# Modulation in blocks of 512 columns, and the first convolution product in pieces inside the attention

## What was changed

The modulation works in blocks of 512 columns, each fetched as two halves of 512 rows (4 blocks at the start, 4 in the convolution, 16 in the merge). The product cc becomes 16 pieces of 12 matmuls, two in each of the attention's steps 1 to 8, in PSUM bank 7; the attention's own output, which changed between banks 6 and 7, keeps bank 6. ScalarE copies out each half. The ring brings both cc chunks ahead of ch and cb, and GpSimd splits the first of them ahead of the wait for the stored values and the band loads. Half of the constants, and the parameters, are loaded once the first modulation weights are in. The gate values are taken out of PSUM between the two halves of the query's rotation. Two runs of filler products (7 and 2, results unused) stand around the turn of the routing positions.

```diff
+AB = 512
+NCV = 8
+ADA_CONV = (1, 0) * 4
+ADA_MERGE = (1, 1, 0) * 8
...
-            for n in range(ADA_FIRST):
-                if n == ADA_FIRST // 2:
+            for n in range(2 * ADA_FIRST):
+                if n == 6:
                     load(0, R_MQ, rows_of(w_in[0, :, :], C_MQ))
-                sp.dma_start(ada_head[:, n, :].rearrange("p (k n) -> p k n", n=CC),
-                             rows_of(ada_w[0, :, :], CC * ADA_ALL[n][1])).then_inc(ada_head_landed[n], 16)
+                kh = n % 2
+                sp.dma_start(ada_head[:, n, :].rearrange("p (k n) -> p k n", n=AB),
+                             rows_of(ada_w[0, 512 * kh:512 * (kh + 1), :], AB * ADA_ALL[n // 2][1], AB))\
+                    .then_inc(ada_head_landed[n], 16)
...
+                if l == 0:
+                    pool.wait_ge(ada_head_landed[2 * ADA_FIRST - 1], 16)
+                    pool.dma_start(cst[:, K_COS:NCONST], const[:, K_COS:NCONST]).then_inc(params_in.sem, 16)
                 pool.dma_start(par[:, :], prm[l, :, NADA:]).then_inc(params_in.sem, 16)
...
+                split(l, R_CONV, 1)
                 pool.wait_ge(*nv_stored[0].at(l, 3))
...
                 band_load(1)
-                split(l, R_CONV)
+                split(l, R_CONV + 1, 1)
...
             def ada_later(n):
-                a = n - ADA_FIRST
                 free_unit(0, U_ADA[n])
-                pe.wait_ge(ada_landed[a % 2], (a // 2 + 1) * 16)
-                ada_rows(n, ada_slot[:, a % 2, :].rearrange("p (k n) -> p k n", n=CC))
+                for kh in range(2):
+                    pe.wait_ge(ada_landed[kh], (n - ADA_FIRST + 1) * 16)
+                    ada_rows(n, kh, ada_slot[:, kh, :].rearrange("p (k n) -> p k n", n=AB))
...
                     if a == 0 and g == 0:
-                        if nb >= 2:
-                            pe.wait_ge(*att_scaled.at(l, nb - 1))
+                        if nb:
+                            pe.wait_ge(*att_scaled.at(l, nb))
...
+                def conv_piece(s, part):
+
+                    if not 1 <= s <= 2 * KB:
+                        return
+                    i, half = (s - 1) // 2, (s - 1) % 2
+                    if part == 0:
+                        if i % 2 == 0 and half == 0:
+                            cc_w[:] = split_chunk(l, R_CONV + i // 2)[1:]
+                        if s > 1:
+                            pe.wait_ge(*emptied(l, U_CC + s - 2))
+                    hi, lo = cc_w
+                    at, f = slice(half * HALF, (half + 1) * HALF), slice(i % 2 * P, (i % 2 + 1) * P)
+                    for k in range(4 * part, 4 * part + 4):
+                        for n, (w, a) in enumerate(((hi, h_hi), (hi, h_lo), (lo, h_hi))):
+                            last = pe.matmul(ps[:, 7, 0:HALF], w[:, k, f], a[:, k, at],
+                                             start=(k == 0 and n == 0), stop=(k == KD - 1 and n == 2))
+                    if part == 1:
+                        last.then_inc(unit_full.sem, 1)
...
                     if s + 2 < 10:
                         scores(s + 2)
+                    conv_piece(s, 0)
                     weigh(s, 0)
                     turn(s, 2)
                     weigh(s, 1)
                     turn(s, 3)
+                    conv_piece(s, 1)
                     weigh(s, 2)
                     weigh(s, 3)
...
+                keep_busy(7)
                 pe.wait_ge(*pos_ready.at(l, 1))
...
                 last.then_inc(posT_ps.sem, 1)
+                keep_busy(2)
+
+            def keep_busy(n):
+
+                for _ in range(n):
+                    pe.matmul(ps[:, 7, :], ones, cst[:, K_ID:K_ID + 512], start=True, stop=True)
...
-            def ada_load(n):
+            def ada_load(n, kh):
...
             def ada_copy(n):
-                act.wait_ge(ada_ps, n + 1)
-                if n >= 2:
+
+                for kh in range(2):
+                    act.wait_ge(ada_ps, 2 * n + kh + 1)
+                    if ADA_FIRST <= n < len(ADA_ALL) - 1:
+                        ada_load(n + 1, kh)
...
-                rope(l, 0, mq, rot_q)
+                rope(l, 0, mq, rot_q, range(2))
+                gate_values(l)
+                rope(l, 0, mq, rot_q, range(2, HM))
                 gate_rows(l)
```

More of the change, by code:

```diff
@@ L70 @@
 CC = CHUNK // KD
-ADA_CHUNKS = 6 * D // CC
-ADA_FIRST = 2 * D // CC
-ADA_LATER = [(0, c) for c in range(ADA_FIRST, ADA_CHUNKS)] + [(1, c) for c in range(ADA_CHUNKS)]
+AB = 512
+ADA_BLOCKS = 6 * D // AB
+ADA_FIRST = 2 * D // AB
+ADA_LATER = [(0, c) for c in range(ADA_FIRST, ADA_BLOCKS)] + [(1, c) for c in range(ADA_BLOCKS)]
 ADA_ALL = [(0, (c + ADA_FIRST // 2) % ADA_FIRST) for c in range(ADA_FIRST)] + ADA_LATER
@@ L91 @@
 RING_LAYER = R_EXP + FFN_CHUNKS
-assert ADA_FIRST == 2 * NSLOT and FFN_CHUNKS % NW == 0
+assert FFN_CHUNKS % NW == 0
 GATHER_BANK = (2, 3, 4, 2, 5, 6, 2, 5)
@@ L116, in ada_conv, with ada_merge @@
     return range(first, first + ADA_CONV[v])
-def ada_of(i):
-    return ADA_FIRST + sum(ADA_CONV) + i
-assert ada_of(3 * KD - 1) == len(ADA_ALL) - 1
+def ada_merge(i):
+    first = ADA_FIRST + sum(ADA_CONV) + sum(ADA_MERGE[:i])
+    return range(first, first + ADA_MERGE[i])
+assert ADA_FIRST + sum(ADA_CONV) + sum(ADA_MERGE) == len(ADA_ALL)
 class Signal:
@@ L244, in mod_row @@
             if n < ADA_FIRST:
-                return view(17700 + n % 2 * CC, CC)
-            return rstd[:, n % 2 * CC:(n % 2 + 1) * CC]
-        ada_head = view(0, ADA_FIRST, CHUNK)
+                return view(17700 + n % 2 * AB, AB)
+            return rstd[:, 0:AB]
+        ada_head = view(0, 2 * ADA_FIRST, CHUNK)
         ada_slot = view(7040, 2, CHUNK)
@@ L273, in step_program @@
         c0x = view(W_AT + 5120, 8, VX)
-        assert ADA_FIRST * CHUNK <= W_AT + 5120 and W_AT + 5120 + 8 * VX <= 17700
+        assert 2 * ADA_FIRST * CHUNK <= W_AT + 5120 and W_AT + 5120 + 8 * VX <= 17700
         nums = [view(ROWS_AT + 4 * T, 8, VX), view(W_AT + 5120 + 8 * VX, 8, VX)]
@@ L296, in step_program, with cc_half @@
         assert NA_C + 2560 <= Y_TOP - KB * T
-        cc_t = view(0, KB, T)
+        cc_spaces = (cst[:, K_COS:K_COS + 3 * HALF], par[:, Q_BV:Q_BV + 3 * HALF], view(NA_C + 1536, 3 * HALF))
+        def cc_half(i, half):
+            at = (half if i < 3 else 2) * HALF
+            return cc_spaces[i if i < 3 else half][:, at:at + HALF]
         u_pad = view(2560, T + 4)
@@ L345, in step_program @@
         consts_set = semaphore("consts_set")
-        params_in = signal("params_in", 4, 16)
-        ada_head_landed = [semaphore(f"ada_head{n}_landed") for n in range(ADA_FIRST)]
+        params_in = signal("params_in", 5, 16)
+        ada_head_landed = [semaphore(f"ada_head{n}_landed") for n in range(2 * ADA_FIRST)]
         ada_landed = [semaphore(f"ada{b}_landed") for b in range(2)]
@@ L497, in step_program @@
         U_NV = unit("dve", NTILE)
+        U_CC = unit("act", 2 * KB)
         U_CV, U_GATE, U_ADA, U_Y = [], [], {}, []
-        for v in range(3 * KB):
-            U_CV.append(unit("act" if v % 6 < 2 else "dve", 1))
+        for v in range(NCV):
+            U_CV.append(unit("dve", 1))
             for n in ada_conv(v):
@@ L504, in step_program @@
             U_GATE.append(unit("act", 1))
-            U_ADA[ada_of(i)] = unit("ada", 1)
+            for n in ada_merge(i):
+                U_ADA[n] = unit("ada", 1)
             U_Y.append(unit("dve", 1))
@@ L509, in u_conv @@
         def u_conv(i, b):
-            return U_CV[6 * (i // 2) + 2 * b + i % 2]
+            return U_CV[4 * (i // 2) + 2 * (b - 1) + i % 2]
         act_before = [sum(1 for k in units[:u] if k == "act") for u in range(len(units) + 1)]
@@ L534, in step_program @@
         for n in range(6):
-            ends[R_CONV + n] = U_CV[2 * n + 1]
+            ends[R_CONV + n] = U_CC + 4 * n + 3 if n < 2 else U_CV[2 * (n - 2) + 1]
         for g in range(12):
@@ L551, in emptied @@
             return dve_emptied.at(l, dve_before[u] + 1)
-        HEAD_BANKS = (0, 4, 0, 4, 0, 2, 4, 6)
+        HEAD_BANKS = (0, 4, 6, 4)
         def ada_bank(n):
@@ L652, in _ @@
                 for j in range(2):
-                    for b, c in enumerate((C_CC, C_CH, C_CB)):
-                        load(l, R_CONV + 3 * j + b, rows_of(win_l, c + CC * j))
+                    load(l, R_CONV + j, rows_of(win_l, C_CC + CC * j))
+                for j in range(2):
+                    for b, c in enumerate((C_CH, C_CB)):
+                        load(l, R_CONV + 2 + 2 * j + b, rows_of(win_l, c + CC * j))
                 for b, w in enumerate((w_pa, w_pb, w_pc)):
@@ L904, in turn_heads, with ada_rows @@
                     last.then_inc(unit_full.sem, 1)
[L906 to L911, removed]
+            def ada_rows(n, kh, w):
+                for kk in range(4):
+                    g = 32 * kk
+                    last = pe.matmul(ps[g:g + 32, ada_bank(n), :], silu_c[:, 4 * kh + kk, :], w[:, kk, :],
+                                     start=(kh == 0), stop=(kh == 1))
```

(140 more changed lines are left out.)

11 lines of the change are left out of this document (5 added, 6 removed).

## The program it belongs to

```python
sh1, sc1, gt1, sh2, sc2, gt2 = modulation(c, ada_w[l], ada_b[l])   # silu(c) @ ada_w + ada_b, 6 x 1024 columns
h = rmsnorm(x, norm1_g[l]) * (1 + sc1) + sh1
p = h @ w_in + b_in          # mq, mk, mv, mo, gates, cb, cc, ch, nq, nk, nv, gt
y_ml = ...                   # bidirectional mLSTM of mq, mk (rotated), mv
y_cv = cb * short_conv(cc * ch, cv_w)            # 512 channels, three taps
y_na = na_latent(nq, nk, nv, ctx_k, ctx_v, rpb)  # window attention, 8 heads x 64
merged = g0 * (y_ml @ w_pa) + g1 * (y_cv @ w_pb) + g2 * (y_na @ w_pc)
x = x + gt1 * (merged @ w_o)
x = x + gt2 * expert_choice_ffn(rmsnorm(x, norm2_g[l]) * (1 + sc2) + sh2, ...)
```

## Where the time went without the edit

| | before |
|---|---|
| median of 3 runs | 3081.14 us (3080.69 to 3086.83) |
| the profiled execution | 3084.54 us, span 3082.8 us, mean granted clock 0.963 |
| busy: PE, DVE, ACT, POOL | 94%, 58%, 45%, 18% of the span |
| chain that ended last | PE 80%, DMA 6%, DVE 6%, issue 3%, ACT 3% |
| transfers of ada_w, 1 MB each, issue to landing | 15.6 us (the 8 at the start), 5.4 us (the other 40) |

### Profiler output for the unedited kernel

How to read it: one execution, slowest core, us unless ns; L and a number is a source line. 1 busy time by engine, 2 the same in 40 slices (tenths; PEclk the granted TensorE clock), 3 DMA queues, 4 the chain that set the end, 5 groups by cost and what they waited for, 6 DMA issues and landing times.

```text
span 3082.8 us, 42181 instructions
## 1 busy us (share of the span) xinstructions
PE 2909.2 (94%) x17534; PEld 2379.0 (77%) x17534; DVE 1800.7 (58%) x2079; ACT 1374.3 (45%) x1775; POOL 539.5 (18%) x214
## 2 busy tenths in 40 slices
PE   5999988999988999999989999899999799999998
PEld 4979877899886676767669698899999567676665
DVE  3650334334437989898976503351242698989897
ACT  3053320111127777677761533211110677777775
POOL 2314313232320000000024143142332100000000
PEclk9989989999998999999999899899999899999999
DMA  9423447456436989898985234231443398989896
GB/s 258 85 42 68 100 119 185 143 147 163 111 117 210 348 275 343 284 343 282 346 265 96 28 69 98 61 69 42 82 83 117 121 344 292 342 290 343 300 331 237
DMA packets 358127, 583.90 MB, mean 189 GB/s; under 512 B 14192, under 2 KB 147312, under 8 KB 357808
## 3 DMA queue, kind: packets, MB, share of 16 engines
q1 hardware_dynamic: 295408, 500.21, 55.0%
q10 hardware_dynamic: 54368, 60.73, 6.3%
q0 software_dynamic: 8160, 20.26, 2.0%
HBM read 567.49 MB, written 9.45 MB: 187 GB/s over the span
## 4 chain that ended last, share of the span: by engine, by line
PE 80%; DMA 6%; DVE 6%; issue 3%; ACT 3%; DVEq 1%; SPq 1%; ACTq 0%; POOL 0%; POOLq 0%
PE ps L842 27%; PE ps L1323 9%; PE ps L1326 9%; PE ps L1331 9%; PE ps L806 6%; PE ps L886 3%; DMA ring<-w_down 2%; PE ps L1240 2%; PE ps L1104 1%; DVE w_lo L2286 1%; PE ps L1021 1%; PE ps L868 1%; SPq L640 1%; PE ps L910 1%; PE ps L1005 1%
## 5 line engine op out<-in xcount | busy, mean ns | idle before, releaser
L2286 DVE TENSOR_TENSOR w_lo<-ring,w_hi 128x2048 fp32r<-128x2048 f32 x256 | 583.9, 2287 | 98.6 <-ACT w_hi L1450 97.7
L842 PE MATMUL ps<-h_hi,w_hi 128*128 128x320 f32 x1760 | 551.7, 313 | 13.8 <-DVE arena L1855 5.7
L842 PE MATMUL ps<-h_lo,w_hi 128*128 128x320 f32 x1760 | 547.3, 311 | 0.0
L842 PE MATMUL ps<-h_hi,w_lo 128*128 128x320 f32 x1760 | 547.1, 311 | 0.0
L1450 ACT ACTIVATE w_hi<-ring 128x2048 fp32r<-128x2048 f32 x256 | 487.0, 1910 | 77.6 <-DMA ring<-w_up 25.3
L682 POOL CAST w_hi<-ring 128x2048 fp32r<-128x2048 f32 (+1 forms) x74 | 139.6, 1887 | 1540.7 <-PE ps L1331 644.9
L1513 ACT ACTIVATE arena<-ps,par 128x640 f32<-128x640 f32 x88 | 69.7, 794 | 673.3 <-PE ps L842 659.8
L842 PEld LDWEIGHTS ps<-h_hi,w_hi 128*128 128x128 f32 x1760 | 333.6, 190 | 22.2 <-issue 12.1
L684 POOL TENSOR_TENSOR w_lo<-ring,w_hi 128x2048 fp32r<-128x2048 f32 (+1 forms) x74 | 342.1, 4623 | 27.9 <-issue 27.4
L842 PEld LDWEIGHTS ps<-h_lo,w_hi 128*128 128x128 f32 x1760 | 333.8, 190 | 0.0
L842 PEld LDWEIGHTS ps<-h_hi,w_lo 128*128 128x128 f32 x1760 | 333.4, 189 | 0.0
(11 more groups left out here) (318 smaller groups left out, 5333.8 us busy)
## 6 DMA issues: line engine op xcount, KB each, us to landing
ring<-w_gate SPq DMA_DIRECT2D x128, 1024.0 KB, 6.2
ring<-w_up SPq DMA_DIRECT2D x128, 1024.0 KB, 6.1
ring<-w_down SPq DMA_DIRECT2D x128, 1024.0 KB, 7.1
ring<-w_in SPq DMA_DIRECT2D x64, 1024.0 KB, 13.4
arena<-ada_w ACTq DMA_DIRECT2D x40, 1024.0 KB, 5.4
arena<-ada_w SPq DMA_DIRECT2D x8, 1024.0 KB, 15.6
arena<-biasT ACTq DMA_DIRECT2D x16, 512.0 KB, 7.0
ring<-w_o SPq DMA_DIRECT2D x8, 1024.0 KB, 15.4
```

What stands on the lines that cost most here:

```text
L842: last = pe.matmul(ps[:, bank(u) + half, 0:HALF], w[:, k, f0:f0 + P], a[:, k, at], start=(k == 0 and part == 0), stop=(k == KD - 1 and par ...
L2286: dve.tensor_tensor(w_los[g % NW], ring[:, s, :], w_his[g % NW].bitcast(F32), ALU.subtract).then_inc(slot_used[s], 1)
```

## A guess before measuring

It took TensorE to bound the kernel where the change acts, with DMA saturated in the first 50 us. Terms 36 + 3 + 4 + 8 + 3 + 3 = 57 us less than 3081 gave 3025 us, between 3004 and 3050.

## On the chip

New time over old: 0.9925, so faster.

The changed kernel takes 3062.26 us (median of 4 runs, 3058.54 to 3066.96) against 3083.09 us of the kernel before: a ratio of 0.9925, 95% interval 0.9904 to 0.9947 (the ratios here are estimates over the runs and differ a little from the quotient of two medians). It is faster, by 21 us where 57 were forecast.

What follows compares the result with a forecast made beforehand.

Steps and rivals of the forecast that it cites:

- The direction: Whole kernel: faster than 3081 us by over 0.2%, chance 0.95; within 0.2%, 0.02; slower, 0.03.
- a gain of 18 us a layer: First convolution product, 29.2 us a layer, moved into the attention: 18 us net in each layer, 36 us.
- The attention's growth: Attention, each layer: about 11 us longer, as pieces fill some 10 us of waits and the clock lifts.
- the term for new waits: Attention: no new waits counted in its growth of about 11 us; some 10 us of existing waits can take pieces.
- tables and parameters leave this stretch and rows of 2 KB replace 1 KB: 8 us: First 50 us, DMA engines saturated: about 1.5 MB of loads leave and rows get wider, saving 8 us.
- the gate values taken ahead of the second half of the rotation: Between 50 and 107 us: can return at most the 6 us that TensorE stands idle; counted as 3 us.
- the wider blocks: Layer 0, convolution and merge: modulation blocks of about 1.9 us save some 3 us, plus 4 us fewer waits.
- The fillers: Filler products before the gather: a gain of 3 us for both layers.

## Afterwards

### Why the prediction was partly right and mostly too large

**The direction and its main cause held.** The forecast was that the first convolution product, 29.2 us a layer by its matmuls, would be hidden in part in the attention's waits, for a gain of 18 us a layer, and make the kernel faster. The kernel went from 3083.09 to 3062.26 us, and moving this product is the main cause. From the traces, attention and this product together shrank from 144.8 to 132.8 us in layer 0 (115.6 plus 29.2 before) and from 143.0 to 133.7 in layer 1, 21 us in all. With the pieces taken out of the attention again and run in a row behind it, the kernel took 3110.21 us, 1.007 times the kernel before: without the interleaving the change costs time. (The split of the pieces' weights ahead of the band loads stayed in that run, where the pieces no longer need it so early.)

**The attention's growth was mis-sized.** The forecast put it at 11 us a layer; it was 17.2 and 20.0. The reasoning that the pieces fill waits and lift the clock was right: the granted clock went from 0.80 to 0.84 up to 0.94 to 0.97, and against the run with the pieces behind it the attention grew by only 9.2 us in layer 0 and 2.2 in layer 1. The step that failed is the term for new waits, which the forecast put at nothing: it left out GpSimd, which feeds this stage. It splits the pieces' first weight chunk and issues the band loads, one behind the other, and TensorE waits for the second: for the bands in the changed kernel (7.4 us in layer 0, 4.9 in layer 1), for the split with the bands put first (7.8 and 6.8). With the bands first and the pieces one step later the wait was 4.0 and 3.7 us and the attentions took 129.9 and 129.8 us, in place of 132.8 and 133.7. The split ahead also makes the bands slow: the ring slot that it frees lets a 1 MB weight chunk start at the same moment, and they land 19.3 us after they leave, against 7.1 to 7.3 in the three kernels whose bands left without such a chunk. The Trainium skill ("DMA: Bandwidth & Descriptors", Queues, rings and completion order) says that each DMA engine takes turns between the queues that have work for it; these landings agree with that. With the bands first and the pieces later the attentions still grew by 14.2 and 16.0 us over the kernel before; less the waits of 4.0 and 3.7 us this leaves 10.2 and 12.3, near the 11 of the forecast. That is a subtraction in one profiled execution. In the changed kernel the same subtraction leaves 9.8 and 15.1 us, so the cause of the remaining 4 us in its layer 1 stays open.

Such a wait can cost more than its length, as the run with the pieces behind the attention showed: there TensorE waited 11.9 us for the bands in layer 1, came out of the wait at half the clock (0.51, after 1.00 before it), and the attention took 131.5 us, 17.8 more than before the change. The Trainium skill ("TensorE: Matmul & The Clock Gate", HAM oscillation) describes how a matmul loop that waits for transfers falls back to the half rate; the rows behind this wait agree, with three transposes in 0.64 us there and in 0.34 at the full clock. In layer 0 of the same execution the wait was 10.5 us and the attention took 123.6; why layer 1 lost so much more is not shown.

**The head was forecast with the wrong sign.** The step "tables and parameters leave this stretch and rows of 2 KB replace 1 KB: 8 us" came true for the weights: the first modulation weights were in at 40.57 us in place of 48.75. But the first query product started at 63.84 us in place of 51.05. The forecast looked at the bandwidth and not at who issues the moved loads: GpSimd, in order, ahead of the split that the first product needs. This split stood 13 us between its two halves until those loads had landed. With the split moved ahead of the loads, and no byte less, the product started at 48.01 us and the kernel took 3048.64 us, 14.7 less than the 3063.36 measured on the same chip for a variant that leaves this split where the change put it and only moves the band loads in the attention. Even then only 3 of the 8 us are left, though the loads that moved are 1.8 MB and not the 1.5 of the forecast: TensorE's last wait for modulation weights ends at 38.17 us, and 9.8 us of products, copies, turns and norm stand between it and the query product, where 2.3 us did in the kernel before (48.75 to 51.05). For 4.0 of these 9.8 us TensorE waits for ScalarE's copy of the last block, which stands behind eight activations of the norm.

**The gate values gave more, the modulation blocks less.** The forecast gave 3 us to the gate values taken ahead of the second half of the rotation; the stretch up to the end of the mLSTM values lost 6.0, about its whole idle time in the kernel before. It gave 7 us to the wider blocks, 3 in matmuls and 4 in waits; convolution and merge of layer 0 shrank by 31.3 us, 2.1 more than the product that left them. A block takes 1.85 us for two chunks of 1.00, which is the forecast size, but TensorE waited 9.9 us for modulation weights there, against 6.3 before, so the fewer waits did not come. These two parts were read from the traces and not run by themselves.

**The fillers came to the forecast size.** From the turn of the positions to the first expert product it takes 14.7 and 13.5 us in place of 16.0 in both layers: 3.9 us where 3 were forecast. This too is read from the traces alone, and it does not show in the stretches: from the first expert product on (to the attention's value product of layer 1, and to the end of the kernel), the profiled execution took 1.6 and 3.8 us longer than that of the kernel before. Whether that comes from the change or from the two executions is not shown.

**Where the missing 36 us are.** By the profiled executions 21 lie in the head (12.8 lost where 8 were to be gained) and 15 in the two attentions (37.2 of growth for 22). The smaller errors nearly cancel.

### What to carry to other kernels

Before a load or a split is moved, list what its issuing engine does in order after it: a transfer moved off the saturated stretch can still stand in front of the one small job that the next stage waits for. Filling an engine's waits with another stage's matmuls is worth more than the idle time shows when the clock is low there, but the fill needs its own operands on time, and their preparation competes with the preparation of the stage it fills. For a last block whose results gate the start, count the serial work behind its last byte and the order in which each engine takes it, not only its transfer.

### What the runs showed of the hardware that was not expected

On GpSimd, the step between a cast and the subtraction that follows it, a drain, takes 0.2 to 0.8 us when none of the engine's own loads are outstanding. With its own loads outstanding it held for 13.0 us (until 59.10, the last load landed at 58.6), 1.8 us with the first split moved ahead (until 59.12, the last load landed at about 58.8) and 7.0 us behind band loads that took 7.3 us. Behind the slow band loads of the changed kernel, which took 19.3 us, the next split held for 19.0 us. In the kernel before it had also held, for 6.5 us behind the band loads, where nobody waited for it. The traces show this in each such place; a drain by itself was not tried, nor a split without one.

With the pieces run behind the attention, TensorE came out of a wait of 11.9 us for transfers at half its clock in layer 1, and was granted 0.51 for the next 35 us of attention. The same attention, with 24 matmuls of another product in each of eight steps, was granted 0.94 and 0.97 of the clock in the two layers.
